# Order of the last two expert steps, and a final norm by halves, in a streamed mixture-of-experts layer

**Profiler page.** One profiled execution on the slowest core, in us unless ns is written; L12 is line 12 of the kernel. 1 busy time (PEld: TensorE's weight loads), 2 busy tenths in 40 slices (PEclk: granted clock), 3 DMA queues, 4 the chain that ended last, 5 costly groups with the idle time before them and its releaser, 6 DMA issues.

```text
span 1268.6 us, 15262 instructions
## 1 busy us (share of the span) xinstructions
PE 1219.5 (96%) x6169; PEld 594.9 (47%) x6169; DVE 427.1 (34%) x780; ACT 291.1 (23%) x475; POOL 19.6 (2%) x27
## 2 busy tenths in 40 slices
PE   7999999999899999999999999999999999998996
PEld 6988998897633333333333333333333333332332
DVE  5646657654422222223222222222222222222223
ACT  4797464554310100001010000010001000000002
POOL 1011002000000000000000000000000000000000
PEclk8999999999999999999999999999999999999999
DMA  8533334684699999999999999999999999999994
GB/s 289 201 141 133 134 134 172 239 312 165 265 411 411 428 428 428 427 429 428 429 428 427 429 429 429 428 428 428 429 429 430 428 428 428 428 429 429 426 428 203
DMA packets 56292, 454.87 MB, mean 359 GB/s; under 512 B 5526, under 2 KB 9788, under 8 KB 31676
## 3 DMA queue, kind: packets, MB, share of 16 engines
q1 hardware_dynamic: 56252, 454.30, 86.6%
HBM read 453.24 MB, written 1.05 MB: 358 GB/s over the span
## 4 chain that ended last, share of the span: by engine, by line
PE 68%; DMA 26%; DVE 3%; ACT 1%; issue 1%; SPq 1%; DVEq 0%
PE bank L918 23%; DMA ring<-in_w_gate_up 22%; PE bank L944 13%; PE bank L490 6%; PE bank L492 6%; PE bank L491 6%; PE bank L862 3%; PE bank L879 3%; DMA ring<-in_w_down 3%; PE bank L872 1%; PE bank L891 1%; DVE ring_split L1328 1%; PE bank L908 1%; PE bank L934 1%; DMA scr<-in_lambda_k 1%
## 5 line engine op out<-in xcount | busy, mean ns | idle before, releaser
L918 PE MATMUL bank<-ring,scr 128*64 128x512 f32 x2048 | 457.1, 596 | 22.7 <-DMA ring<-in_w_gate_up 20.9
L918 PEld LDWEIGHTS bank<-ring,scr 128*64 128x64 f32 x2048 | 139.9, 137 | 320.9 <-issue 259.9
L944 PE MATMUL bank<-ring,scr 128*64 128x512 f32 x1008 | 230.1, 598 | 3.3 <-DMA ring<-in_w_down 3.3
L1703 DVE TENSOR_TENSOR xs<-bank,xs 128x512 f32<-128x512 f32 x128 | 82.4, 686 | 358.8 <-PE bank L879 358.7
L1231 ACT ACTIVATE scr<-scr 128x512 f32<-128x512 f32 x32 | 20.2, 630 | 562.1 <-DVE scr L1726 562.1
L944 PEld LDWEIGHTS bank<-ring,scr 128*64 128x64 f32 x1008 | 66.9, 136 | 124.1 <-issue 116.3
L1328 DVE TENSOR_TENSOR ring_split<-ring,ring_split 128x1024 fp32r<-128x1024 f32 x88 | 106.5, 1221 | 48.4 <-ACT ring_split L998 47.5
L998 ACT ACTIVATE ring_split<-ring 128x1024 fp32r<-128x1024 f32 x88 | 92.7, 1059 | 74.6 <-PE bank L492 66.7
L1726 DVE TENSOR_SCALAR scr<-bank 128x512 f32<-128x512 f32 x32 | 22.1, 692 | 224.0 <-PE bank L918 224.0
L490 PE MATMUL bank<-hT_split,ring_split 128*128 128x256 f32 x320 | 91.2, 285 | 0.0
L491 PE MATMUL bank<-xn_split,ring_split 128*128 128x256 f32 x320 | 90.0, 281 | 0.0
(11 more groups left out here) (253 smaller groups left out, 1021.4 us busy)
## 6 DMA issues: line engine op xcount, KB each, us to landing
ring<-in_w_gate_up SPq DMA_DIRECT2D x128, 2048.0 KB, 31.6
ring<-in_w_down SPq DMA_DIRECT2D x63, 2048.0 KB, 33.4
ring<-in_w_in SPq DMA_DIRECT2D x9, 2048.0 KB, 8.0
ring<-in_w_mem_kv SPq DMA_DIRECT2D x4, 2048.0 KB, 7.9
ring<-in_w_out SPq DMA_DIRECT2D x2, 2048.0 KB, 8.5
ring<-in_w_mem_q SPq DMA_DIRECT2D x2, 2048.0 KB, 8.2
ring<-in_w_mem_o SPq DMA_DIRECT2D x2, 2048.0 KB, 8.5
ring<-in_w_in SPq DMA_DIRECT2D x4, 512.0 KB, 7.2
```

What stands on the lines that cost most here:

```text
L918: ins = pe.matmul(bank[k // 2][SLOTS * (k % 2):SLOTS * (k % 2) + SLOTS, :], xe[:, (j + 1) % 2, 2 * (q % 2) + r, q // 2, :], w[:, r, HALF * ...
L944: ins = pe.matmul(bank[2][SLOTS * h:SLOTS * h + SLOTS, :], actT[:, P * r + SLOTS * q:P * r + SLOTS * q + SLOTS], w[:, r, HALF * h:HALF * h ...
L1703: ins = dve.tensor_tensor(part, bank[b + h][:, :], part, ALU.add)
```

**Timings so far.**

- median of 3 runs: 1269.18 us
- profiled execution: its own time, its span: 1270.28 us, 1268.6 us
- TensorE (PE) busy: 1219.5 us (96%)
- VectorE (DVE), ScalarE (ACT) busy: 427.1 us, 291.1 us
- one gate and up matmul (L918), one down matmul (L944): 596 ns, 598 ns
- one add of a spread half, 128x512 (L1703): 686 ns
- square of a tile at the end, 128x1024 (L1257): 1.06 us
- DMA rate, 1219 to 1236 us; 1243 to 1250; 1250 to 1257: 430, 375, 21 GB/s
- a store of 512 KB, issue to landing: 2.6 us

**Task.**

```python
D_MODEL, SEQ, N_EXPERTS, TOP_K, D_FF = 1024, 256, 32, 4, 1024

def moe_ffn(h, w_router, b_router, w_gu, b_gu, w_down, b_down):
    logits = (xf @ w_router).astype(jnp.float32) + b_router.astype(jnp.float32)
    top_val, top_idx = lax.top_k(logits, TOP_K)
    gate = jax.nn.softmax(top_val, axis=-1)
    ...
    def run_block(args):
        tok, g, e = args
        xb = xf[tok]
        hgu = xb @ w_gu[e] + b_gu[e]
        glu, lin = jnp.split(hgu, 2, axis=-1)
        glu = jnp.minimum(glu, SWIGLU_LIMIT)
        lin = jnp.clip(lin, -SWIGLU_LIMIT, SWIGLU_LIMIT)
        act = glu * jax.nn.sigmoid(SWIGLU_ALPHA * glu) * (lin + 1.0)
        y = act @ w_down[e] + b_down[e]
        return y.astype(jnp.float32) * g[:, None]
    ...
    out = jnp.zeros((n_tok, d), jnp.float32).at[row_tok].add(ys.reshape(n_rows, d))

x = x + moe_ffn(rms_norm(x, norm_ffn[l]), w_router[l], b_router[l], w_gate_up[l],
                b_gate_up[l], w_down[l], b_down[l])
return rms_norm(x, norm_final)
```

**Modification.** Expert 30's down units are loaded, and done, ahead of the gate and up of expert 31. Spreads of 29 and 30 are moved with them. The activation of 31 then comes between its gate and up and its down, with no other matmuls between. The last down unit is loaded in four pieces with a semaphore each. In the end part, adds, squares, scalings and stores are by halves of 512 columns; both square roots of ScalarE stand behind all four squares, and the table for the square root is loaded ahead of the last down result's copy.

```diff
--- before.py
+++ after.py
@@ -269,6 +269,8 @@
         expert_in = [sem(f"expert_in{k}") for k in range(RING)]
         extra_in, final_gain_in = sem("extra_in"), sem("final_gain_in")
         expert_used = sem("expert_used")
+        last_in = [sem(f"last_in{r}") for r in range(4)]
+        half_added, half_squared, out_ready = sem("half_added"), sem("half_squared"), sem("out_ready")
         out_done = sem("out_done")
         dve_step, act_step, filler_ready = sem("dve_step"), sem("act_step"), sem("filler_ready")
         mask_ready = sem("mask_ready")
@@ -384,6 +386,13 @@
                 sp.dma_start(to, w_down[0, e, HALF * q:HALF * q + HALF, :]
                              .rearrange("(p j) n -> p (j n)", j=4)).then_inc(arrived, 16)
 
+            def load_last_down(b, m, e):
+
+                to, _, _ = expert_unit(b, m)
+                rows = w_down[0, e, HALF:D, :].rearrange("(p j) n -> p j n", j=4)
+                for r in range(4):
+                    sp.dma_start(to[:, D * r:D * r + D], rows[:, r, :]).then_inc(last_in[r], 16)
+
             def await_place(b, m):
 
                 if isinstance(b, int) and m < 8:
@@ -439,19 +448,29 @@
             def steps(b, first, last):
 
                 for j in range(STEPS):
+                    swapped = last and j == STEPS - 2
+                    if swapped:
+                        for q in range(2):
+                            await_place(b, 6 * j + 4 + q)
+                            load_down(b, 6 * j + 4 + q, (STEPS * b + j) % E, q)
                     if not (last and j == STEPS - 1):
                         for q in range(4):
-                            m = 6 * j + 4 + q
+                            m = 6 * j + 4 + q + 2 * swapped
                             if first and m == 5:
                                 sp.wait_ge(mo_read, MEM_HEADS)
                                 sp.dma_start(brow, b_router.partition_broadcast(P)
                                              .rearrange("p a d -> p (a d)")).then_inc(late_in, 16)
                             await_place(b, m)
                             load_gate_up(b, m, (STEPS * b + j + 1) % E, q)
+                    if swapped:
+                        continue
                     for q in range(2):
                         m = 6 * j + 8 + q
                         await_place(b, m)
-                        load_down(b, m, (STEPS * b + j) % E, q)
+                        if last and j == STEPS - 1 and q == 1:
+                            load_last_down(b, m, (STEPS * b + j) % E)
+                        else:
+                            load_down(b, m, (STEPS * b + j) % E, q)
 
             steps(0, True, False)
             sp.wait_ge(route_ready, 1)
@@ -464,9 +483,11 @@
                          .rearrange("p a d -> p (a d)")).then_inc(final_gain_in, 16)
             steps(middle + 1, False, True)
             for a in range(TT):
-                sp.wait_ge(xn_ready, 4 + a)
-                sp.dma_start(out[0, P * a:P * a + P, :], xn[:, a, :]).then_inc(out_done, 16)
-            sp.wait_ge(out_done, 16 * TT)
+                for h in range(2):
+                    sp.wait_ge(out_ready, 2 * a + h + 1)
+                    sp.dma_start(out[0, P * a:P * a + P, HALF * h:HALF * h + HALF],
+                                 xn[:, a, HALF * h:HALF * h + HALF]).then_inc(out_done, 16)
+            sp.wait_ge(out_done, 16 * 2 * TT)
 
 
         @block.tensor
@@ -879,6 +900,77 @@
                     ins = pe.matmul(bank[b + h][:, :], comb[rows, buf, a * P:a * P + P],
                                     y[rows, :], start=True, stop=True)
                 ins.then_inc(spread_full, 1)
+
+            def down(b, ms, j, i, between, last=False):
+
+                pe.wait_ge(y_ready, i)
+                pe.matmul(bank[2][:, :], esel[:, j % 4, :], bdn, start=True, stop=False)
+                pe.wait_ge(actT_ready, i + 1)
+                for q in range(2):
+                    w, arrived, count = expert_unit(b, ms[q])
+                    if not (last and q == 1):
+                        pe.wait_ge(arrived, count)
+                    w = w.rearrange("p (j n) -> p j n", j=4)
+                    for r in range(4):
+                        if last and q == 1:
+                            pe.wait_ge(last_in[r], 16)
+                        for h in range(2):
+                            ins = pe.matmul(bank[2][SLOTS * h:SLOTS * h + SLOTS, :],
+                                            actT[:, P * r + SLOTS * q:P * r + SLOTS * q + SLOTS],
+                                            w[:, r, HALF * h:HALF * h + HALF],
+                                            start=False, stop=(q == 1 and r == 3))
+                    ins.then_inc(expert_used, 1)
+                    if q == 0:
+                        between()
+
+            def turn_act(i):
+
+                pe.wait_ge(act_ready, i + 1)
+                pe.wait_ge(actT_ready, i)
+                for r in range(4):
+                    ins = pe.transpose(bank[3][:, r * P:r * P + P], act[:, r:HALF:4], ident)
+                ins.then_inc(actT_full, 1)
+                pe.wait_ge(pickg_ready, i + 1)
+                pe.wait_ge(comb_ready, i)
+                for a in range(TT):
+                    ins = pe.transpose(bank[5][:, a * P:a * P + P], pickg[:, a, :], ident)
+                ins.then_inc(comb_full, 1)
+
+            def swapped_step(b, j, i):
+
+                turn_act(i)
+                pe.wait_ge(y_ready, i)
+                pe.wait_ge(added, 2 * i - 2)
+                spread(i - 1, 0, (j - 1) % 2)
+
+                def second():
+                    pe.wait_ge(added, 2 * i - 1)
+                    spread(i - 1, 1, (j - 1) % 2)
+
+                down(b, (6 * j + 4, 6 * j + 5), j, i, second)
+                pe.wait_ge(esel_ready, i + 2)
+                for b2 in range(2):
+                    pe.matmul(bank[b2][:, :], esel[:, (j + 1) % 4, :], bgu[b2], start=True, stop=False)
+                pe.wait_ge(xe_ready, i + 2)
+                for q in range(4):
+                    w, arrived, count = expert_unit(b, 6 * j + 6 + q)
+                    pe.wait_ge(arrived, count)
+                    w = w.rearrange("p (j n) -> p j n", j=2)
+                    for r in range(2):
+                        for k in range(4):
+                            ins = pe.matmul(
+                                bank[k // 2][SLOTS * (k % 2):SLOTS * (k % 2) + SLOTS, :],
+                                xe[:, (j + 1) % 2, 2 * (q % 2) + r, q // 2, :], w[:, r, HALF * k:HALF * k + HALF],
+                                start=False, stop=(q == 3 and r == 1))
+                    ins.then_inc(expert_used, 1)
+                    if q == 0:
+                        pe.wait_ge(y_ready, i + 1)
+                        pe.wait_ge(comb_ready, i + 1)
+                        pe.wait_ge(added, 2 * i)
+                        spread(i, 0, j % 2)
+                    if q == 1:
+                        pe.wait_ge(added, 2 * i + 1)
+                        spread(i, 1, j % 2)
 
             def step(b, j, i, prev, cur, nxt, nxt2):
 
@@ -948,9 +1040,6 @@
                         ins.then_inc(expert_used, 1)
                         if q == 0 and nxt2:
                             gather_turn(i + 2)
-                        if q == 1 and not nxt:
-                            pe.wait_ge(added, 2 * i - 1)
-                            spread(i - 1, 1, (j - 1) % 2)
 
             pe.wait_ge(bias_ready, 1)
             pe.wait_ge(xn_ready, 3)
@@ -965,9 +1054,13 @@
                 for j in range(STEPS):
                     step(b, j, STEPS * b + j, "second", True, True, True)
             b = middle + 1
-            for j in range(STEPS):
-                step(b, j, STEPS * b + j, "second", True, j < STEPS - 1, j < STEPS - 2)
+            for j in range(STEPS - 2):
+                step(b, j, STEPS * b + j, "second", True, True, True)
+            swapped_step(b, STEPS - 2, STEPS * b + STEPS - 2)
             n = STEPS * b + STEPS
+            turn_act(n - 1)
+            down(b, (6 * STEPS + 2, 6 * STEPS + 3), STEPS - 1, n - 1, lambda: None, last=True)
+            pe.wait_ge(comb_ready, n)
             pe.wait_ge(y_ready, n)
             spread(n - 1, 0, 1, 0, xg)
             pe.wait_ge(added, 2 * n - 2)
@@ -1249,13 +1342,35 @@
                 for j in range(STEPS):
                     step(b, j, STEPS * b + j, True, True, True, True)
             b = middle + 1
-            for j in range(STEPS):
-                step(b, j, STEPS * b + j, True, True, j < STEPS - 1, j < STEPS - 2)
+            for j in range(STEPS - 2):
+                step(b, j, STEPS * b + j, True, True, True, True)
+
+            def turned_act(j, i):
+                act_e.wait_ge(actT_full, i + 1)
+                act_e.wait_ge(expert_used, 6 * i + 4)
+                act_e.activation(actT, bank[3][:, :], ACT.Copy).then_inc(actT_ready, 1)
+                act_e.wait_ge(comb_full, i + 1)
```

(68 more changed lines are left out.)

**Effect.** Run time stayed within half a per cent, up by 0.35%.

The changed kernel takes 1273.32 us (median of 8 runs, 1271.91 to 1274.78), where the kernel before takes 1269.22 us in the same series (8 runs, 1266.46 to 1270.47). The ratio is 1.0035, 95% interval 1.0024 to 1.0046: slower by 3.0 to 5.8 us. The profiled execution took 1271.91 us with a span of 1270.2 us, so it is the fastest of the eight; the one of before, at 1270.28 us, is among the slowest of its own.

What follows compares the result with a forecast made beforehand. The weight stream was taken to bound the kernel up to the last units, TensorE from there. 1269.2 + 2.0 (chain) + 0.8 (tail) gave 1272.0 us, rounded to 1271.9 for a little overlap, range 1268.8 to 1273.8.

Steps and rivals of the forecast that it cites:

- The chain behind the last gate and up unit: From that unit's arrival to the end of the down matmuls: 15.3 us instead of 13.3, so +2.0 us.
- The clock behind the wait: Down matmuls behind TensorE's wait for expert 31's activation: priced at 7.3 us, with no term for a lower clock.
- The tail: Last copy to last scaling: 9.6 us instead of 8.55, smaller last store gives 0.2 back: +0.8 us.
- The last down unit in four pieces: Load of expert 31's last down unit: splitting saves nothing, as its pieces lie in SBUF before they are needed.
- The arrival of the last gate and up unit: End of the weight stream: expert 31's last gate and up unit takes the place that lands at 1243.65 us.
- The prediction's sign of a faster end: Last gate and up unit lands 2 us earlier and half squares run at 0.6 us: then about 1268.0 us.
- The sum: Whole kernel: 1269.2 + 2.0 + 0.8, 1272.0 us, rounded to 1271.9 for a little overlap.

**Why the prediction was right in the main, and which steps of it were not.**

The main cause of the slower time is the new order.
**The chain behind the last gate and up unit: right.** The prediction added up 15.3 us from the arrival of the unit in the sixth of the last eight places to the end of the down matmuls, against 13.3 before: +2.0. With the order alone changed it was 15.28, and with five extra matmuls in the gap, behind which the clock was at 1.00, 15.28 again: +1.98. Cutting two operations of VectorE from the activation took 1.39 us off this stretch and brought the kernel to 1270.09 us.

**The clock behind the wait: missing from the sum.** TensorE waits 2.91 us for the activation. The prediction priced the matmuls behind it at 7.3 us, close to the 7.19 they had taken behind a busy TensorE, and put the clock at nothing without a reason. In both traces of the changed kernel the granted clock fell to 0.50 near the end of the wait (about 0.5 us behind it in one, 0.2 ahead of it in the other) and stayed there for about three us, and the 32 down matmuls took 8.14 and 7.68 us instead of 7.09, with the transposes ahead of them slower too (0.87 and 1.12 instead of 0.74 us); the stretch was 16.46 and 16.25 us long instead of 15.28. The fall does not come every time: with the order alone changed, TensorE waited the same 2.91 us in the trace and went on at 1.00. Over the runs it shows in the mean granted clock: 0.9928 for the changed kernel, 0.9945 with five extra matmuls in the wait, 0.9943 for the kernel before. That mean also holds low stretches that all these kernels share, so it bears out the fall but doesn't place it. Those five matmuls, which compute nothing that is used, took the kernel from 1272.72 to 1270.75 us. The Trainium skill, in "TensorE: Matmul & The Clock Gate", § HAM oscillation, advises against long idle gaps in TensorE's work because its clock is then throttled again. The runs agree with that advice: filling 2.43 us of this gap of 2.91 gave back 1.8 us, plus or minus 0.85, of which the traces' stretch shows 0.97.

**The tail: the direction of its parts right, three sizes off.** The prediction had +0.8 us: 9.6 us from the last copy to the end of the last scaling instead of 8.55, and 0.2 back from a smaller last store. Measured was 9.13 and 0.6 to 0.7 back, which together is nothing (11.54 to 11.61 us against 11.65). Taking expert 30's second spread out of this stretch was to save 0.6; with the order alone changed it saved 0.34. That left 7.95 us, and from there to 9.6 the halves were to cost 1.65; they cost 0.92 in the new order (9.13 against 8.21) and 1.02 in the old. The four half squares came 0.62 us apart, not 0.75; and the store that ends the kernel, 256 KB instead of 512, ended 2.4 to 2.5 us behind the last scaling instead of 3.1. That both roots wait for all four squares is only half of the price: with the tail by halves alone, the first scaling started 0.51 us later than before, the second tile's followed 0.38 later still, behind VectorE's one more small operation and the slower scaling, and took 0.13 longer itself. All in all the halves lose about 0.4 us, and the removed spread pays for it.

**The last down unit in four pieces: right that it saves nothing in the new order**, where TensorE never waits for it in any trace. The reason given, that the stream is over by about 1250 us, was too simple. With the old order and the tail by halves, TensorE waited 0.79 us for this unit, until 1253.13, although from 1250 on only 82 GB/s flowed. The new order hides this, since its down of the last unit starts at 1253.5 or later. The Trainium skill, in "Perfetto Trace Analysis", § DMA Optimizations, says that splitting DMAs into smaller chunks "may allow some to start sooner". No run here splits this unit in the old order, where TensorE was seen to wait for it.

**The arrival of the last gate and up unit: right within its scatter.** It was taken to land where the down unit had landed, at 1243.65. The changed kernel's traces have 1242.13 and 1243.69, the others 1241.84 to 1244.40, with the old order at 1243.65 and 1242.68. No effect of the order of the last loads on the stream shows beyond this scatter. The prediction's sign of a faster end, a landing 2 us earlier with half squares at 0.6 us, nearly came about in the changed kernel's first trace (1.5 us earlier, 0.62 us), yet that run took 1271.91 us and not the 1268.0 given for that case. The prediction's own terms give 1269.3 for it (1271.9 less 2 for the landing and less four times 0.15 for the squares), and the run also lost 1.2 us to the low clock.

**The sum.** +2.0 for the chain, about 0.0 for the tail and 1.0 to 1.2 for the clock is 2.9 to 3.1 us in the two traces. Measured were +4.1 us in the medians of the first series (3.0 to 5.8) and +3.2 when the changed kernel was run again (1.5 to 4.2). The prediction's +2.7 came near by luck: a tail overrated by 0.8 us stood in for a clock of 1.0 to 1.2 that it left out. The traces leave about 1 us of the first series' +4.1 unexplained. Whether the fall costs more in some runs than in the two traces stays open: the medians with and without the five matmuls differ by 1.97 us, the traces by 0.95.

**What to carry to other kernels.**

When steps are put in another order so that less work stands behind the last load, price the chain that the old order hid: here an activation, its transposes and a copy, 4.5 us at full clock from the last matmul of gate and up to the first of down, came to lie bare, where another expert's down units had covered them. Ask of every wait of TensorE so made at what clock it will start again; if the gap can't be closed, a few matmuls on data at hand can be cheaper than none, if they end before the gap does: five were, while ten made the stretch 1.3 us longer than five did. If a tail is split into halves, count what each half adds, a small operation here and 0.13 us of scaling there: 0.6 us from the smaller last store was spent on them and on the wait for all four squares. To put each root right behind its own tile's squares is the obvious next step; no run here tried it. In the changed kernel's trace the first tile's mean was ready at 1263.29 us and its root began at 1263.69, so an estimate from these two is at most 0.4 us.

**What the runs showed of the hardware.**

- The same wait of 2.91 us left TensorE at 0.50 of its clock behind it in two traces and at 1.00 in a third. A wait of 1.52 us, one of 0.55 us behind extra matmuls, and one of 2.44 us for a weight unit in the kernel before left it at 1.00, in one trace each.
- The scatter of one kernel's runs goes with the granted clock: over the 35 runs of the kernel before, time and mean clock have a correlation of -0.77, with 0.9 us for each 0.001 of the clock; over its 23 later runs it is -0.84, with 0.8 us. Where the clock was low differs: in the trace of the kernel before it was 0.54 from 10 to 20 us and 1.00 from 1240 to 1260, in the changed kernel's first trace 0.85 and then 0.87 from 1250 to 1260. So the mean clock of one run doesn't tell whether it fell at the end.
- The last unit of a stream can be ready well behind the point where the rate falls: at 1253.09 us, with 82 GB/s from 1250 to 1252 and 8 GB/s from 1252 to 1254.
- The last store of 256 KB ended 0.6 us sooner behind its scaling than one of 512 KB (2.4 to 2.5 against 3.0 to 3.1 us).
